# Six FFN weight tiles cast from DRAM to DRAM in block 0's mixer, and the scaling of the constants moved behind the third conv channel tile

## What was changed

`PRECAST` names tiles 14, 16, 17 (first, third and fourth of `w_gate`) and 25, 26, 28 (first, second and fourth of `w_up`). Two new units of block 0, `pc0` ahead of `g0` and `pc1` behind `g3`, issue for three tiles each a DMA from `wpack` to `wsc` on the GpSimd queue. The first three wait for the load of `rep` channel 3, the others for what was last loaded into ring slot 1. The tiles are put in `stored`, so that every later use loads bf16 through the SyncE queue. All six are in `LATE_STORE`. The four DVE operations that scale the constants move into the unit `wcv` (behind conv channel tiles 0 to 3) and now also wait for `vT` of channel tile 2.

```diff
+PRECAST = (14, 25, 26, 16, 28, 17)
-ORDER = (("start xt0 ... conv0 k conv1 q ln g0 g1 g2 g3",
+ORDER = (("start xt0 ... conv0 k conv1 q ln pc0 g0 g1 g2 g3 pc1",
...
-            allc = list(cbufs)
-            P.add("dve", lambda e: e.tensor_scalar(out=gb[:], in0=gb[:], scalar1=-1.0, ...), R=allc, W=[Bc])
-            P.add("dve", ... cvec[:, 1:3, :] * 0.5 ..., R=[Bc], W=[Bc])
-            P.add("dve", ... gng * 0.5 ..., R=[Bc], W=[Bc])
-            P.add("dve", ... convw4 * 0.5 ..., R=[Bc], W=[Bc])
+            def build_consts():
+                allc = list(cbufs)
+                P.add("dve", lambda e: e.tensor_scalar(out=gb[:], in0=gb[:], scalar1=-1.0, ...),
+                      R=allc + [BvT[2]], W=[Bc])
+                ... the other three as before ...
...
                 if meta:
+                    for i in range(2):
+                        @unit(0.1, f"pc{i}")
+                        def _(i=i):
+                            for tile in PRECAST[3 * i:3 * i + 3]:
+                                P.add("pool", lambda e, tile=tile: e.dma_start(out=wsc[tile], in_=wpack[tile]),
+                                      R=[Brep[3], [Bw[1]]][i], W=[Bwsc[tile]], dkey=f"pc{tile}")
+                                stored.add(tile)
+
                     @unit(0.1, "wcv")
                     def _():
+                        build_consts()
                         build_par()
                         build_wcv()
```

More of the change, by code:

```diff
@@ L37 @@
 LATE_STORE = frozenset(t for t in range(N_WT) if W_Q <= t < W_O or (t >= W_FG and t % 3))
-ORDER = (("start xt0 xt1 xt2 xt3 mt c0 c1 rep0 c2 c3 rep1 wcv z decay v0 v1 v2 v3 vm km conv0 k conv1 q ln g0 g1 g2 g3",
+ORDER = (("start xt0 xt1 xt2 xt3 mt c0 c1 rep0 c2 c3 rep1 wcv z decay v0 v1 v2 v3 vm km conv0 k conv1 q ln pc0 g0 g1 g2 g3 pc1",
           "ktr sc0 kv sc1 gains ln0 ln1 ln2 ln3 o0 o1 y0 o2 y1 o3 y2 y3 "
@@ L557, in build @@
             Bpar = Buf("par")
-            allc = list(cbufs)
[L560 to L567, removed]
+            def build_consts():
+                allc = list(cbufs)
+                P.add("dve", lambda e: e.tensor_scalar(out=gb[:], in0=gb[:], scalar1=-1.0, scalar2=None, op0=ALU.mult),
+                      R=allc + [BvT[2]], W=[Bc])
+                P.add("dve", lambda e: e.tensor_scalar(out=cvec[:, 1:3, :], in0=cvec[:, 1:3, :], scalar1=0.5, scalar2=None,
+                                                       op0=ALU.mult), R=[Bc], W=[Bc])
+                P.add("dve", lambda e: e.tensor_scalar(out=gng[:], in0=gng[:], scalar1=0.5, scalar2=None, op0=ALU.mult),
+                      R=[Bc], W=[Bc])
+                P.add("dve", lambda e: e.tensor_scalar(out=convw4[:], in0=convw4[:], scalar1=0.5, scalar2=None, op0=ALU.mult),
+                      R=[Bc], W=[Bc])
             Bwcv = [Buf(f"wcv{c}") for c in range(4)]
```

## The computation

```
h = concat(meta_tokens, x)
u = rms_norm(h, norm_mix_g) @ w_in                 # 1024 -> 2576
c_val, c_gate, q, k, v, g, gate_lr = split(u)
y_conv = silu(layernorm(depthwise_causal_conv31(c_val * sigmoid(c_gate)) + conv_b))
y_gla  = gated linear attention(q, k, v, decay from gate_lr), per-head rms_norm(norm_g), * silu(g)
h = h + concat(y_conv, y_gla) @ w_out
h = h + (silu(n @ w_gate) * (n @ w_up)) @ w_down   # n = rms_norm(h, norm_ffn_g), 1024 -> 2816 -> 1024
out = rms_norm(h, norm_final_g)[:, N_META:]
```

## Where the time went without the edit

| | before |
|---|---|
| median of 3 runs | 1551.28 us (1548.98 to 1625.91) |
| profiled execution: its own time / span of its slowest core | 1555.21 us / 1553.7 us |
| PE busy | 1444.6 us (93%) |
| DVE, ACT, POOL busy | 51%, 35%, 17% |
| moved by DMA | 297.55 MB |
| granted TensorE clock, median of either die | 0.987, 0.983 |
| cores, first to last instruction | 1530.8 to 1553.7 us |

### Its profile

How to read it: one execution, slowest core, us unless ns; L and a number is a source line. 1 busy time by engine, 2 the same in 40 slices (tenths; PEclk the granted TensorE clock), 3 DMA queues, 4 the chain that set the end, 5 groups by cost and what they waited for, 6 DMA issues and landing times.

```text
span 1553.7 us, 26365 instructions; the slowest of 8 cores (1530.8 to 1553.7 us)
## 1 busy us (share of the span) xinstructions
PE 1444.6 (93%) x8290; PEld 690.4 (44%) x8290; DVE 790.7 (51%) x1739; ACT 546.5 (35%) x964; POOL 266.8 (17%) x359
## 2 busy tenths in 40 slices
PE   0878799999999999999999999999999999999995
PEld 0444454444444444444444444444444445444442
DVE  2368448525565246544384445744475454744324
ACT  2465362415424254224433054222542245211101
POOL 2042151122510123001400024001320023000000
PEclk9989899999999999999999999999999999999998
DMA  9568898899978984499745986379744975365551
GB/s 185 130 165 206 189 199 172 180 233 270 252 203 208 253 272 129 137 201 250 231 136 159 215 247 197 126 199 249 232 141 144 219 243 181 123 197 175 198 163 55
DMA packets 127992, 297.55 MB, mean 192 GB/s; under 512 B 48992, under 2 KB 59616, under 8 KB 127856
## 3 DMA queue, kind: packets, MB, share of 16 engines
q1 hardware_dynamic: 65424, 199.92, 40.6%
q0 software_dynamic: 23904, 86.49, 25.3%
q10 hardware_dynamic: 38528, 9.44, 4.7%
HBM read 276.22 MB, written 46.40 MB: 208 GB/s over the span
## 4 chain that ended last, share of the span: by engine, by line
PE 81%; DMA 11%; issue 3%; ACT 2%; DVE 2%; POOL 0%; SPq 0%; DVEq 0%; ACTq 0%; POOLq 0%
PE ps L671 58%; PE ps L1288 18%; DMA wring<-wsc 4%; DMA wring<-wpack 4%; DMA small<-gla_norm_g 2%; PE ps L650 1%; PE ps L758 1%; DMA h<-xin 1%; DMA out<-h 1%; PE ps L868 0%; PE ps L1191 0%; PE ps L1164 0%; PE ps L1159 0%; ACT rep L1023 0%; DVE xn_tm L637 0%
## 5 line engine op out<-in xcount | busy, mean ns | idle before, releaser
L671 PE MATMUL ps<-x2T,wring 128*128 128x512 bf16 (+1 forms) x2912 | 641.7, 375 | 18.5 <-DMA wring<-wsc 9.6
L671 PEld LDWEIGHTS ps<-x2T,wring 128*128 128x128 bf16 x2912 | 278.2, 98 | 343.4 <-issue 37.6
L1288 PE MATMUL ps<-wring,actT 128*128 128x512 bf16 x1408 | 310.8, 379 | 1.2 <-DMA wring<-wpack 1.2
L1272 DVE SCALAR_TENSOR_TENSOR ftmp<-ftmp,ps 128x512 f32<-128x512 f32 x176 | 120.7, 686 | 253.7 <-ACT ftmp L1271 245.1
L1271 ACT ACTIVATE ftmp<-ps 128x512 f32<-128x512 f32 x176 | 105.2, 598 | 349.4 <-PE ps L671 328.2
L1288 PEld LDWEIGHTS ps<-wring,actT 128*128 128x128 bf16 x1408 | 136.5, 98 | 168.8 <-issue 8.8
L671 PE MATMUL ps<-xT,wring 128*128 128x512 bf16 x736 | 168.4, 385 | 4.7 <-ACT xT L655 2.0
L1274 DVE SCALAR_TENSOR_TENSOR actT<-ftmp,ps 128x512 bf16<-128x512 f32 x176 | 120.1, 686 | 45.1 <-PE ps L671 41.3
L671 PE MATMUL ps<-wring,xT 128*128 128x512 bf16 x512 | 120.6, 385 | 5.4 <-DMA wring<-wpack 3.4
L671 PE MATMUL ps<-wring,yT 128*128 128x512 bf16 x512 | 119.9, 383 | 6.0 <-issue 3.7
L671 PEld LDWEIGHTS ps<-xT,wring 128*128 128x128 bf16 x736 | 71.9, 99 | 92.0 <-issue 10.7
(11 more groups left out here) (179 smaller groups left out, 1220.6 us busy)
## 6 DMA issues: line engine op xcount, KB each, us to landing
wring<-wsc SPq DMA_DIRECT2D x303, 512.0 KB, 5.1
wring<-wpack POOLq DMA_DIRECT2D x75, 512.0 KB, 9.6
wsc<-wring SPq DMA_DIRECT2D x48, 512.0 KB, 6.8
h<-xin POOLq DMA_DIRECT2D x28, 512.0 KB, 12.6
out<-h POOLq DMA_DIRECT2D x28, 512.0 KB, 5.4
rep<-vsc POOLq DMA_DIRECT2D x24, 543.0 KB, 7.9
rep<-vsc SPq DMA_DIRECT2D x8, 543.0 KB, 6.4
yT<-rep SPq DMA_DIRECT2D x64, 64.0 KB, 3.5
```

The costliest lines, as they stand in the source:

```text
L671: ins = e.matmul(pt_ap, lhsT=lhs(kc), rhs=rhs(kc), start=(kc == 0), stop=(kc == KC - 1))
L1272: P.add("dve", lambda e: e.scalar_tensor_tensor(out=th[:], in0=th[:], scalar=1.0, in1=pg[:], op0=ALU.add, op1=ALU.mult), R=[Bpg, Bth], W=[ ...
L1288: ins = e.matmul(ps[t][:], lhsT=actT[:, j, t * 128:(t + 1) * 128], rhs=wd3[:, j - j0, :], start=(j == 0), stop=(j == NJ - 1))
```

## A guess before measuring

PE was taken as busy without a break from 190 us, so only gains ahead of that reach the end, in full: 1551.3 - 11 - 7 + 3 = about 1536 us, 8 times in 10 between 1521 and 1549.

## Measured

The kernel needs nearly the same time, 0.37% less.

The changed kernel takes 1545.24 us (median of 20 runs; 1553.33 for the kernel before on the same chips). The ratio to the kernel before is 0.9963, 95% interval 0.9945 to 0.9981: about 5.7 us faster, where 15 were forecast. The medians, here and in the experiments, take in executions in which the cores of one die ran at a lower granted clock (down to 0.81); the ratios and their intervals leave these out.

The account below looks back on a forecast made before the run.

Parts of the forecast that it names:

- The start: Block 0's norms: with the constants' scaling gone from ahead of them, first projection matmul at about 26 us, 15 us earlier.
- What the start is worth: Block 0's mixer: conv round trip and wcv build latencies take part of the earlier start, leaving 11 us net.
- The casts in the mixer: Block 0's mixer: six casts stand ahead of other GpSimd queue loads (w_g, w_out, x), costing 3 us.
- The strongest way to the other side: Block 0's mixer: casts fill engines when rep, w_g, w_out are wanted, over 20 us; earlier start becomes weight waits; about 1560 us.
- 7 us off block 1's wait for its v weights: Block 1's v projection: its 17.75 us wait on a cast load shrinks as six FFN tiles come as bf16, 7 us.
- Later stages give nothing: Stages behind block 1's v projection: no gain, since PE doesn't wait there for casts to speak of.

## Afterwards

### Why the prediction was wrong

The forecast was 1536 us (1521 to 1549), 15 us faster; the ratio measured is 0.9963 (0.9945 to 0.9981), about 5.7 us faster, at 1545.24. **The main cause of what was measured: the six DRAM to DRAM casts fill the DMA engines in block 0's mixer (busy share 0.99 in 60 to 150 us, 0.73 before) and cost 17.1 us up to block 1's conv, more than the 15.8 that the earlier start gave there; a gain of about 10 us behind it is what was left.** "Block 1's conv" is the start of block 1's conv matmuls, at 192.4 us before and 193.7 after (means of the cores, as are the differences below).

- *The start.* It was said that the scaling of the constants holds back block 0's norms by its 17.85 us wait for gla_norm_g, and that the first projection matmul would move from 41.65 to about 26. It moved to 23.88. The bound named for the norms, gmix, is what the trace shows (0.28 us of idle time, ended by gmix). The weights, expected at 22 to 26, held nothing up. Right in mechanism.
- *What the start is worth.* 11 us net were expected, since the mixer's latencies would take part of it. With the scaling moved and no tile cast ahead, 15.8 us of it still stood at block 1's conv, and the kernel took 1537.82 us, ratio 0.9885 (0.9835 to 0.9935). The term was sized too low: of the 17.8 us won at the first matmul only 2.0 were lost up to there. That what is won before 190 us then reaches the end in full was right; in this kernel the time behind block 1's conv was 1348.7 us, 1349.8 before.
- *The casts in the mixer: the step that failed.* They were priced at 3 us, as casts ahead of other loads of the GpSimd queue. With the casts added and the scaling left at its old place, block 1's conv came 13.5 us later; on top of the moved scaling it was 17.1. What they delayed was not chiefly the queue they are in, but the eight 64 KB loads of yT, the conv half of the mixer's output, issued by SyncE: on the slowest core they landed in 28.1 us where they took 4.3 (mean of the cores 23.5 and 4.6), and one issue held SyncE for 9.59 us. The last of the eight was issued at 127.0 us in the mean of the cores, against 110.9 with the scaling moved and no casts, and the out projection, which reads them, waited 10.2 to 17.1 us, 12.9 in the mean. The share of the GpSimd queue in the engines' time in that stretch went from 38.4 to 63.5%. With the casts cut to 8 of their 128 rows and everything else in its place, the conv came back by 14.1 us and the ratio was 0.9864. The strongest way to the other side, named in the prediction, came near to this: the casts fill the engines. It named rep, w_g and w_out as the loads that suffer, where it was yT, and over 20 us, where it was 17.1.
- *7 us off block 1's wait for its v weights: wrong.* The forecast took 7 us off because block 1's v projection waits 17.75 us for a cast load. Those 17.75 us were read off the chain of waits, which runs back along the transfer. PE was idle for only 3.44 us of it, since it had other matmuls of block 0 to do meanwhile. After the change the piece of the chain is 18.40 us and PE's idle time 3.0. At most the idle time could be won, and nearly none was. These PE waits of 60 to 210 us after the change show both facts in one view:

```profile
PE ps L674 <- DMA yT<-rep: 17.1, 1, 17.1
...
PE ps L674 <- DMA wring<-wpack: 3.0, 1, 3.0
```

- *"Later stages give nothing", since PE is busy without a break from 190 us on and doesn't wait there for casts: wrong.* In 200 to 575 us PE stood idle for 12.5 us before, 7.6 of them in waits for cast loads; after the change it was 6.6 and 1.5, and with the scaling moved and no casts 14.0 and 8.6 (means of the cores). The six tiles had been cast twice and stored at their second use. In 190 to 400 us, 37 casts became 29 and 18 stores 12, and the first two stretches from one block's conv to the next shortened by 4.1 and 5.3 us. The kernels in which these six tiles come as bf16 have 1338 to 1344 us behind block 1's conv; the two without have 1349 and 1350. The shorter waits account for some 6 of the 10.5 us; whether it is the casts or the stores that count was not tried.

Put together, at the mean core: -15.8 by the constants and +17.1 by the casts up to block 1's conv, -10.5 behind it, sum about -9.1 (mean span of the cores, 1542.1 to 1533.0). The timed ratio, which goes by the slowest core of each run, gives 5.7. The terms forecast for the start and against it in the mixer were 11 and 3, those found 15.8 and 17.1; the 7 us forecast for block 1's wait were not found there, and the gain behind it that was found, 10.5, stood in the sum as nothing.

The DMA engines are shared between the queues: the loads that suffered are SyncE's, the casts GpSimd's. The Trainium skill says so too (DMA: Bandwidth & Descriptors, Queues, rings and completion order): each engine takes turns between its queues, a whole packet at a time. If the profile's packets are taken for those of the page, packets of 4.48 us would then be the harm. The runs bear out little of that: with the same bytes in packets of 4096, yT landed in 20.4 us instead of 23.5 (means of the cores), and the kernel was no faster (0.9975); the engines stayed as full (0.99 in both).

What stays open: whether, and why, six casts cost more than twice what three do (14.1 us at block 1's conv, against 2.6 for the first three alone and 5.4 for the second). The engines' busy share in 60 to 150 us was 0.72 with none of the casts whole, 0.86 and 0.87 with three, and 0.99 with six. That the yT loads still find free time on the engines with three and none with six fits, but nothing isolates it.

### What to carry to other kernels

Holes in the DMA row of a stage in which PE waits for results of other engines are not free room: look there for small transfers on the path (here 64 KB each, 4.3 us) and ask what they would take behind the new traffic. A piece in the chain of waits is not idle time of the bottleneck engine; what can be won by a quicker transfer is bounded by that engine's own idle time ahead of the instruction that waited. Two changes that act on one stage should be timed apart: here the moved scaling alone gives 1.15%, the casts alone cost 0.42%, and together they looked like a small success (0.37%).

### What the runs showed of the hardware

- A DRAM to DRAM cast of one tile (1 MB of float32 in, 512 KB of bf16 out) became 16 packets of 32768 bytes written, with a median of 4.48 us each on the slowest core: 4.3 us of all 16 engines. The cast of the same tile into SBUF is 128 packets of 4096 bytes at 0.32 us, 2.6 us of all engines. The way through DRAM is about 1.7 times as dear, and it doesn't spare the load that follows. Described as rows of 4096 bytes, 128 packets a tile, it was as dear, about 4.2 us in the mean of the cores.
- Which is faster for a load from DRAM into an SBUF tile, 16 large or 128 small descriptors, the Trainium skill leaves open (DMA: Bandwidth & Descriptors, Rules for kernel authors). Here, for a cast between two DRAM tensors, neither the engine time (4.3 and 4.2 us) nor the time of the kernel (0.9963 and 0.9975 of before) told the two forms apart.
- With the engines full, the longest issue of one of the eight yT loads on SyncE took 3.7 to 9.6 us, by core, against 0.65 us for the same eight issues before. A queue that is held like this delays every later load on it: the last of the eight was issued at 127.0 us, against 110.9 with the scaling moved and no casts.
- A wait costs somewhat more than its length. In 130 to 145 us, inside the yT wait of the slowest core, the granted clock was 0.50, and the 32 matmuls behind the wait took 8.79 us, where 32 at the full clock take 7.08: some 1.7 us more. By 150 to 155 us the clock was back at 1.00. Over 60 to 150 us the granted clock was 0.78 to 0.85 by core, and 0.91 to 0.94 before, where PE was busier (54.9 to 60.7 us against 70.8 to 73.8). PE busy and clock by stretch (after, slowest core; columns: PE, PEld, DVE, ACT, POOL busy us, PEclk, DMA share, which counts a packet where it starts and so can pass 1, and GB/s):

```profile
100.00:120.00 20.00, 16.49 (x86) 8.10 (x87) 13.99 (x49) 10.45 (x21) 6.08 (x10) 0.83 0.94 125
120.00:140.00 20.00, 5.45 (x33) 2.12 (x31) 11.10 (x36) 10.30 (x15) 2.37 (x3) 0.72 1.01 266
140.00:160.00 20.00, 11.28 (x48) 4.68 (x48) 6.23 (x20) 3.22 (x5) 0.29 (x1) 0.76 0.81 222
```
